# Turned keys that cross between the row halves, and a new order of the scores, in paged sample attention

## The diff under test

Of the eight key tiles, the four of the pages 8 to 15 (k = 4 to 7) are copied so that the two halves of the rows trade places: ScalarE writes the turned rows 0 to 63 to rows 64 to 127, VectorE the turned rows 64 to 127 to rows 0 to 63. The queries, and the keys of the new tokens, are laid out to match. The scores of each step are then four products on the straight halves followed by four on the crossed ones, with the four page quads in banks 0 to 3 in a new order. The compressed scores become four products of 64 rows and 32 columns instead of two of 128 by 128, and stand ahead of the turned tiles. `FRONT` now lists who copies each tile: "A" ScalarE, "D" VectorE, "AD" half each.

```diff
-FRONT = "AAADADDAAA"
+FRONT = ("A", "A", "A", "D", "AD", "AD", "D", "A", "AD", "AD")
+SCORE_BANKS = {1: 2, 3: 3, 0: 0, 2: 1}
 TURNED = (0, 1, 2, 3, 4, 5, 8, 9, 6, 7)
...
+        def crossed(k):
+
+            return k in (4, 5, 6, 7)
+
+        def keys_place(number, k, half):
+
+            rows = slice(0, 128) if half is None else slice(64 - 64 * half, 128 - 64 * half)
+            return skv(number, k // 2)[rows, 2 * (k % 2):2 * (k % 2) + 2, 0:256]
+
+        def keys_turned(j, half):
+
+            rows = slice(0, 128) if half is None else slice(64 * half, 64 * half + 64)
+            return PS[rows, 6 + j % 2, :].rearrange("p (q c) -> p q c", q=2)
...
                         if k < 8:
-                            nc.scalar.copy(skv(t.at(1), k // 2)[:, 2 * (k % 2):2 * (k % 2) + 2, 0:256],
-                                           PS[:, 6 + j % 2, :].rearrange("p (q c) -> p q c", q=2)).then_inc(sa_fa, 1)
+                            half = 0 if crossed(k) else None
+                            nc.scalar.copy(keys_place(t.at(1), k, half), keys_turned(j, half)).then_inc(sa_fa, 1)
...
-                took(4, 5)
+                took(4, 6)
                 if prev is not None:
                     exps_sel(prev)
                 took(7, 10)
...
+                pe.wait_ge(sa_new, t.value(1, 0))
+                for g in range(KVH):
+                    o, gp = 64 * (g % 2), g // 2
+                    ins = mm(PS[32 * g:32 * g + 32, 5, 0:NC], QZ[o:o + 64, gp, number, 32 * g:32 * g + 32],
+                             KC[o:o + 64, gp, bass.ds(t.at(1), 1), 0:NC].rearrange("p a n -> p (a n)"))
+                ins.then_inc(sa_cs, 1)
                 for j in range(10):
-                    if j >= 2:
-                        pe.wait_ge(sa_fa if FRONT[j - 2] == "A" else sa_fd, front_value(t, j - 2))
+                    if j >= 2 and "A" in FRONT[j - 2]:
+                        pe.wait_ge(sa_fa, front_value(t, j - 2, "A"))
+                    if j >= 2 and "D" in FRONT[j - 2]:
+                        pe.wait_ge(sa_fd, front_value(t, j - 2, "D"))
...
-                    if j == 1:
-                        pe.wait_ge(sa_new, t.value(1, 0))
-                        for g in range(2):
-                            ins = mm(PS[:, 5, 0:NC], QZ[:, g, number, :],
-                                     KC[:, g, bass.ds(t.at(1), 1), 0:NC].rearrange("p a n -> p (a n)"), g == 0, g == 1)
-                        ins.then_inc(sa_cs, 1)
...
-                def four(lower, upper):
-
-                    for gp in range(2):
-                        for o, parts in ((0, lower), (1, upper)):
-                            g, p = 2 * gp + o, 64 * o
-                            for bank, c, w, K in parts:
+                def scored(straight, across):
+
+                    for half, parts in enumerate((straight, across)):
+                        for bank, c, w, K in parts:
+                            for g in range(KVH):
+                                p, gp = 64 * (g % 2 ^ half), g // 2
                                 ins = mm(PS[32 * g:32 * g + 32, bank, c:c + w],
                                          QZ[p:p + 64, gp, number, 32 * g:32 * g + 32], K(p, gp))
                     return ins
 
-                def both(a, b):
-                    four(a, b)
-                    return four(b, a)
-
                 def part(c):
-                    return [(c, 0, 512, lambda p, gp: skv(number, c)[p:p + 64, :, 128 * gp:128 * gp + 128])]
+                    return [(SCORE_BANKS[c], 0, 512, lambda p, gp: skv(number, c)[p:p + 64, :, 128 * gp:128 * gp + 128])]
...
-                both([(4, 0, 512, lambda p, gp: SWKT[p:p + 64, gp, :])], [new(0), new(1)]).then_inc(sa_part, 1)
+                scored([(4, 0, 512, lambda p, gp: SWKT[p:p + 64, gp, :])], [new(0), new(1)]).then_inc(sa_part, 1)
                 if number:
                     out_turn(t.value(1, 0))
-                both(part(2), part(3)).then_inc(sa_part, 1)
+                scored(part(1), part(3)).then_inc(sa_part, 1)
                 pe.wait_ge(sa_done, t.value(1, 0, base=START.sa_done))
-                both(part(0), part(1)).then_inc(sa_s, 1)
+                scored(part(0), part(2)).then_inc(sa_s, 1)
...
-                        tcopy(skv(t.at(1), k // 2)[:, 2 * (k % 2):2 * (k % 2) + 2, 0:256],
-                              PS[:, 6 + j % 2, :].rearrange("p (q c) -> p q c", q=2)).then_inc(sa_fd, 1)
+                        half = 1 if crossed(k) else None
+                        tcopy(keys_place(t.at(1), k, half), keys_turned(j, half)).then_inc(sa_fd, 1)
...
                 took(3)
+                took(4)
                 dve.wait_ge(sa_ce, t.value(1, 1))
                 lk.link(ts(rs(155, 156), rs(141, 142), 1e-30, None, ALU.max))
                 lk.link(nc.vector.reciprocal(rs(155, 156), rs(155, 156)))
                 ts(SPC[n][:, 0:NC], SPC[n][:, 0:NC], rs(155, 156), None, ALU.mult).then_inc(sa_cn, 1)
                 took(5)
                 took(6)
+                took(8)
+                took(9)
 
                 dve.wait_ge(sa_imp, t.value(1, 1))
...
-                for c in (2, 3, 0, 1):
-                    if c == 2:
+                for c, bank in SCORE_BANKS.items():
+                    if bank == 2:
                         dve.wait_ge(sa_part, t.value(2, 2))
...
+def copies_of(who, first=0, last=10):
+
+    return sum(who in engines for engines in FRONT[first:last])
+
+
+def front_value(t, j, who):
+
+    return t.value(copies_of(who), copies_of(who, 0, j + 1))
```

More of the change, by code:

```diff
@@ L1125, in took @@
                     for j in range(first, last):
+                        assert "A" in FRONT[j]
                         act.wait_ge(sa_ft, t.value(10, j + 1, base=START.sa_ft))
@@ L1727, in turns @@
                     if j < 2:
-                        pe.wait_ge(sa_fa, t.value(FRONT.count("A"), FRONT.count("A") * fronts + j - 1))
+                        pe.wait_ge(sa_fa, t.value(copies_of("A"), copies_of("A") * fronts + j - 1))
+                        pe.wait_ge(sa_fd, t.value(copies_of("D"), copies_of("D") * fronts + j - 1))
                     pe.wait_ge(sa_ba if j % 2 == 0 else sa_bd, t.value(3, j // 2, base=START.sa_ba))
@@ L2024, in _ @@
                 o, gp = 64 * (g % 2), g // 2
-                for r in range(GRP):
-                    ins = ts(QZ[o:o + 64, gp, :, 32 * g + 8 * r:32 * g + 8 * r + 8],
-                             PS[o:o + 64, 6, 64 * (2 * r + gp):64 * (2 * r + gp) + 64].rearrange("p (b t) -> p b t", b=NB),
+                for half in (o, 64 - o):
+                    ins = ts(QZ[half:half + 64, gp, :, 32 * g:32 * g + 24].rearrange("p b (r t) -> p r b t", r=GRP),
+                             PS[o:o + 64, 6, 0:384].rearrange("p (r g b t) -> p r g b t", r=GRP, g=2, b=NB)[:, :, gp, :, :],
                              SCALE, None, ALU.mult)
@@ L2030, in _ @@
             dve.wait_ge(r_turned, 12)
-            tcopy(Kn.rearrange("p s g n -> p (s g n)"), PS[:, 7, 0:256]).then_inc(r_spread, 2)
+            for half in range(2):
+                tcopy(Kn[64 - 64 * half:128 - 64 * half, :, :, :].rearrange("p s g n -> p (s g n)"),
+                      PS[64 * half:64 * half + 64, 7, 0:256]).then_inc(r_spread, 1)
             dve.wait_ge(cp_sum, PT + PAGE_TILES // 2)
@@ L2131, in took @@
                 def took(j):
+                    assert "D" in FRONT[j]
                     dve.wait_ge(sa_ft, t.value(10, j + 1, base=START.sa_ft))
@@ L2183, in masks @@
                 nc.vector.tensor_reduce(rs(151, 152), rs(147, 149), AX, ALU.max, negate=True).then_inc(sa_m, 1)
-                for c in (2, 3, 0, 1):
-                    if c == 2:
+                for c, bank in SCORE_BANKS.items():
+                    if bank == 2:
                         dve.wait_ge(sa_part, t.value(2, 2))
                         step_dve(380)
-                    elif c == 0:
+                    elif bank == 0:
                         dve.wait_ge(sa_s, t.value(1, 1, base=START.sa_s))
@@ L2191, in masks @@
                     lk.did(ttr(SM[:, 512 * c:512 * c + 512].rearrange("p (n k) -> p n k", k=SB),
-                               PS[:, c, :].rearrange("p (n k) -> p n k", k=SB), bc(SMB[:, 8 * c:8 * c + 8], SB), 1.0, -3e38,
+                               PS[:, bank, :].rearrange("p (n k) -> p n k", k=SB), bc(SMB[:, 8 * c:8 * c + 8], SB), 1.0, -3e38,
                                ALU.add, ALU.max, rs(142 + c, 143 + c)))
@@ L2248, in w_count @@
     return 16 * (n // 2 + 1)
-def front_value(t, j, who=None):
-    who = who or FRONT[j]
-    return t.value(FRONT.count(who), FRONT[:j + 1].count(who))
+def copies_of(who, first=0, last=10):
+    return sum(who in engines for engines in FRONT[first:last])
+def front_value(t, j, who):
+    return t.value(copies_of(who), copies_of(who, 0, j + 1))
 def last_turn(t):
```

## The program it belongs to

```python
def nsa_core(q, q_pos, kc_blk, vc_blk, gather_sel, n_sel_blocks, kvw, kw_pos):
    s_c = jnp.einsum('bqgrd,bngd->bgrqn', q, kc_blk) * scale          # compressed scores, 127 blocks
    p_c = masked_softmax(s_c, blk_end[None, :] <= q_pos[:, None])
    o_c = jnp.einsum('bgrqn,bngd->bqgrd', p_c.astype(dt), vc_blk)
    imp = p_c.sum(axis=2)
    ...
    _, idx = lax.top_k(score, min(N_SEL, n_sel_blocks))               # 16 of 33 blocks of 64 tokens
    ...
    s_s = jnp.einsum('bqgrd,bgqnkd->bgrqnk', q, kv_g[..., 0, :]) * scale
    p_s = masked_softmax(s_s ..., mask_s ...)
    o_s = jnp.einsum('bgrqnk,bgqnkd->bqgrd', p_s.astype(dt), kv_g[..., 1, :])
    s_w = jnp.einsum('bqgrd,bkgd->bgrqk', q, kvw[:, :, 0]) * scale    # window, 512 tokens
    p_w = masked_softmax(s_w, mask_w)
    o_w = jnp.einsum('bgrqk,bkgd->bqgrd', p_w.astype(dt), kvw[:, :, 1])
    return o_c, o_s, o_w
```

## The kernel as it stood

| | |
|---|---|
| median of 3 runs | 1089.09 us (1088.05 to 1097.92) |
| profiled execution, span | 1093.2 us |
| TensorE busy (matmul) | 1006.5 us, 92% |
| VectorE busy | 592.3 us, 54% |
| ScalarE busy | 308.2 us, 28% |
| HBM traffic over the span | 142 GB/s |
| a steady turn, 940.84 to 961.15 us | 20.31 us: matmul busy 19.27, VectorE 13.08, ScalarE 9.03, DMA share 0.79 at 266 GB/s |

### Its profile

How to read it: one execution, slowest core, us unless ns; L and a number is a source line. 1 busy time by engine, 2 the same in 40 slices (tenths; PEclk the granted TensorE clock), 3 DMA queues, 4 the chain that set the end, 5 groups by cost and what they waited for, 6 DMA issues and landing times. The chain is left out here.

```text
span 1093.2 us, 17594 instructions
## 1 busy us (share of the span) xinstructions
PE 1006.5 (92%) x6562; PEld 619.9 (57%) x6562; DVE 592.3 (54%) x1334; ACT 308.2 (28%) x749; POOL 68.5 (6%) x120
## 2 busy tenths in 40 slices
PE   6999999999778999999999996779998899998997
PEld 3576676776544445776474464555555555655443
DVE  3206898778355559996000006468785566656113
ACT  4310000010150141111111115257776435434001
POOL 0000000000000000000000005110000121120000
PEclk9999999999898999999999987689999999999899
DMA  8623663554333533762022102453103777673202
GB/s 332 210 60 116 193 188 88 148 155 154 124 95 92 154 119 89 213 201 83 34 77 77 39 1 78 148 217 148 39 1 117 269 263 282 230 252 136 97 1 86
DMA packets 45727, 147.79 MB, mean 135 GB/s; under 512 B 8393, under 2 KB 20170, under 8 KB 38858
## 3 DMA queue, kind: packets, MB, share of 16 engines
q1 hardware_dynamic: 40522, 129.89, 36.9%
q0 software_dynamic: 5120, 16.78, 4.5%
HBM read 139.63 MB, written 15.27 MB: 142 GB/s over the span
## 5 line engine op out<-in xcount | busy, mean ns | idle before, releaser
L1180 PE MATMUL PS<-arena 128*32 128x64 f32 (+18 forms) x5468 | 853.4, 381 | 24.6 <-DMA arena<-in_cmem 3.1
L1180 PEld LDWEIGHTS PS<-arena 128*128 128x128 f32 (+6 forms) x5468 | 494.7, 152 | 362.2 <-issue 224.7
L1183 PE MATMUL PS<-arena 128*128 128x128 f32 (+3 forms) x1094 | 170.6, 296 | 54.5 <-ACT arena L830 11.0
L1183 PEld LDWEIGHTS PS<-arena 128*128 128x128 f32 (+3 forms) x1094 | 126.3, 149 | 103.1 <-issue 40.6
L2009 DVE SCALAR_TENSOR_TENSOR arena<-arena 128x576 f32<-128x576 f32 x8 | 5.8, 757 | 130.7 <-ACT arena L1003 130.5
L1810 DVE TENSOR_TENSOR arena<-arena 128x2048 f32<-128x2048 f32 x32 | 73.2, 2288 | 1.4
L1811 DVE TENSOR_TENSOR arena<-arena 128x2048 f32<-128x2048 f32 x32 | 73.1, 2284 | 0.0
L1084 ACT ACTIVATE arena<-arena 128x512 f32<-128x512 f32 (+3 forms) x96 | 52.9, 554 | 21.2 <-DVE arena L2076 21.2
L2076 DVE CUSTOM_DVE_ANT_0 arena<-PS,arena 128x512 f32<-128x512 f32 (+3 forms) x96 | 41.4, 486 | 19.4 <-PE PS L1180 19.3
L537 POOL DMA_DIRECT2D arena<-in_csel x64 | 34.5, 539 | 232.7 <-PE PS L1183 110.0
L1969 DVE TENSOR_TENSOR arena<-arena,PS 128x512 f32<-128x512 f32 x16 | 11.0, 686 | 59.0 <-PE PS L1180 59.0
(11 more groups left out here) (184 smaller groups left out, 535.2 us busy)
## 6 DMA issues: line engine op xcount, KB each, us to landing
arena<-in_wall SPq DMA_DIRECT2D x20, 2048.0 KB, 8.9
arena<-in_ccmp SPq DMA_DIRECT2D x128, 256.0 KB, 3.7
arena<-in_csel POOLq DMA_DIRECT2D x64, 256.0 KB, 6.0
arena<-in_csel SPq DMA_DIRECT2D x64, 256.0 KB, 5.8
arena<-in_cmem SPq DMA_DIRECT2D x32, 256.0 KB, 4.0
arena<-in_win SPq DMA_DIRECT2D x8, 1024.0 KB, 10.4
out_win_s<-in_win SPq DMA_DIRECT2D x1, 8064.0 KB
arena<-in_xp SPq DMA_DIRECT2D x1, 2048.0 KB, 16.7
```

The lines of the kernel that those rows point to most:

```text
L1180: return nc.tensor.matmul(out, lhsT, rhs, start=start, stop=stop, skip_group_check=True)
L1183: return nc.tensor.transpose(out, in_, ident[0:in_.shape[0], 0:in_.shape[0]])
```

## Measured

The edit cost 0.75% of the run time.

Side by side on the same chips the kernel before took 1095.34 us (median, 1088.05 to 1097.92) and the changed one 1102.89 us (1099.44 to 1105.38): ratio 1.0075, 95% interval 1.0048 to 1.0102, so about 8 us slower. The profiled execution of the changed kernel took 1102.52 us, its span is 1100.8 us.

The account below looks back on a forecast made before the run. It took VectorE's mask chain ahead of the value products to bound the turn: seven turns at +0.4 us (some +0.9), about +4, less about 2 in the last, gave +1 to +2 us: 1090.5 us, between 1078 and 1099.

Parts of the forecast that it names:

- mask work: VectorE's mask chain for the next turn: starts after the tenth tile's copy, about 951.5, ends near 953.9, delaying value products.
- the shorter scores: Selected, window and compressed scores on TensorE: at most about 2.5 us less per turn, with value products not earlier.
- Eight tiles at once: Selected scores on TensorE: if all eight 64x32 tiles run together, 1.7 us of 3.6 us falls away.
- +0.4 us: Each of seven turns: value products come some 0.4 us later behind VectorE's later mask chain.
- +0.9 us: Some turns, where the page load ends just before the ninth tile: the later mask chain costs about 0.9 us.
- 2 us in the last turn: Last turn, where the scores stand open: about 2 us saved.

## Review

### Why the prediction was right in its direction and too small in its size

**The main cause.** The kernel took 1102.89 us where the kernel before took 1095.34 beside it. Its turns, one per sequence, became 1.64 us longer (20.54 to 22.18 us, mean of six), because TensorE now waits for the page loads in every turn: 9.2 us in six waits, where it was 0.7 us in two. With the page loads of the later turns left out, the changed kernel's turn fell to 20.49 us and its time to 1.0006 of the kernel before (0.9982 to 1.0031), from 1.0075; the kernel before did not gain by the same edit (1.0006, 20.37 us). So the loads, with the slow clock that follows the waits for them, carry the whole loss.

**Why the loads came to wait.** Page places, loads and value products form a loop: value products free a place, GpSimd issues (4.62 us for the four pages that matter), the load lands (5.64 us), the fifth tile is turned, and 10.83 us later the same value products run again, 21.23 us in a turn at full clock. Before, the last part took 9.06 us. With the other parts as they are (the middle landing time of GpSimd's pages is 5.9 us before and 5.8 after) that would close in 4.62 + 5.64 + 0.14 + 9.06 = 19.5 us, an estimate, under the 20.37 us which the engines took for a turn without loads. The change put more between the arrival of a page and the value products: two copying engines per crossed tile, the exponential behind two of these tiles instead of one, and VectorE's mask work behind the last tile and ahead of the first value copy. The mask work's share was tried: moved behind that copy, it gave 21.29 us and a ratio of 1.0025 (0.9996 to 1.0054), and a turn at full clock went round in 20.2 us, 10.0 of them from the fifth tile on. The shares of the two others are argued from the order of the program, not shown.

**What was right.** The forecast said that the shorter scores would not reach the end of the turn, and that the kernel would be no faster. Eight tiles at once were seen: 40 score instructions in 2.24 us where 32 took 3.65. The mask work was foreseen to start only after the tenth key tile and so to delay the value products. It does: they waited 0.71 us for VectorE in a turn of the changed kernel, and with the loads gone the mask work still costs 0.59 us per turn. For the engines alone this part was worked out closely. The forecast put the start of the mask work at 951.5 us, its end at 953.9 and the output transpose 0.7 us before the 940.54 of the kernel before, so 11.7 and 14.1 us behind that transpose; with the loads left out the changed kernel has 11.65 and 14.08. It put the turn at +0.4 us, and without loads on either side it is +0.12 (20.49 against 20.37). So slower by a little was right, but most of the slowdown came from elsewhere, and for that the direction was luck.

**The step that failed.** The forecast gave the page loads a price only in some turns, +0.9 us where a load ends just before the ninth key tile and delays the mask work, and summed seven turns to +4 us less 2 us in the last turn, +1 to +2 us in all. That term was wrong in its place and its size. The loads end a wait at the fifth tile in each of the six turns; these cost 9.8 us, and with the loads left out the changed kernel's six turns are 10.1 us shorter. The forecast had moved the scores and copies earlier without asking whether the pages would be there: counted from the output transpose, the fifth tile's bank was free after 5.6 us (943.24 to 948.84) where TensorE had begun the tile after 6.5 us (940.54 to 947.03), and the third value group, which frees the places, ended after 17.3 us (960.58) where it had ended after 15.6 us (956.09). So TensorE came to the tile 0.9 us sooner and set the places free 1.8 us later. The 2 us in the last turn did not come either (17.64 against 17.66 us): its page scores took 2.06 us instead of 3.65, but the first transposes behind the exponential began 7.54 us after the output transpose (1009.48 to 1017.02) where they had begun after 7.70 (1001.80 to 1009.50). The kernel before also stood at 1095.34 us beside the changed one, not at the 1089.09 us that the forecast started from; 1.0075 times 1089.09 would be 1097.3 us.

**A second effect that was not foreseen.** After page waits of 1.03 to 2.66 us the granted clock fell in four of six turns, to 0.86 to 0.92 of full on the mean of the turn, and these turns took 21.8 to 23.9 us where two at full clock took 21.1 and 21.2. A part of this can be read from the trace: from the fifth tile to the end of the third value group these four turns took 11.3 to 11.8 us and the two others 10.8, some 2.8 us in all of the 10.1 us that went with the loads. Had all six turns been like the two at full clock, the loads would cost 4.1 us (six times 21.18 less 20.49), an estimate. What the slow clock costs in all is not shown: with ten useless transposes per turn in the gap the clock stayed at full speed, but the transposes took the time of the wait (1.0 us of waits were left), and the kernel was as slow as without them (mean turn 21.75 us, ratio 1.0075).

**What stays open.** Putting the page-score exponential ahead of the copies of the fifth and sixth tiles made no difference (1.0084), so the share of that one order in the longer loop is not shown. How much of the 9.2 us of waits is owed to the slow clock of the turn before, which sets the places free later, was not tried. What the crossed copies cost by themselves was not tried.

### What to carry to other kernels

Where loads reuse a few places, write down the loop (free, issue, land, use, free again) beside the engines' own turn. If the two are close, as the 19.5 and 20.4 us here, a faster engine can run into the loads, and whatever the change puts between the arrival and the last use makes the whole kernel longer. When a stage is made shorter, look which chain begins behind it: here the next wait hung on the window maximum and ScalarE's copies, and not on the page scores.

### What the runs showed of the hardware

Eight products of 64 rows and 32 columns ran at once on TensorE, four of them into one PSUM bank and four into another, with the two halves of the rows writing the same bank in different partitions: 32 instructions of 512 columns took 2.06 us where the order of the kernel before, four at a time, took 3.65. The granted clock was 0.60 in the 4.2 us behind a standstill of TensorE of 1.03 us (from 906.77) and 1.00 in the 3.2 us behind one of 1.06 us (from 949.77), so the gap alone did not decide it. With ten transposes in the gap it was 1.00 in all six turns.
